# The mean of a convolution's LayerNorm: channel groups summed on VectorE, then one fp32 matmul

## The edit

The sum over the 32 groups is now formed by one `tensor_reduce` on VectorE, from bf16 into the fp32 tile `rstd`, which is otherwise written only later, in `conv_norm`. One matmul in fp32 against an fp32 copy of the block matrix replaces the first 32 matmuls of `stats`. The 32 matmuls over the squares stay. To make room, `tmph` moves into the arena.

```diff
-        tmph = sb("tmph", [128, 4, HL], F32)
+        blk32 = sb("blk32", [128, 128], F32)
...
+        tmph = arena[:, 0, 0:8 * HL].bitcast(F32).rearrange("p (a b) -> p a b", b=HL)
...
             def stats(k):
                 e.wait_ge(S["cvo"], 4 * k + 4)
                 bk = take("st", k, 0)
-                for gr in range(32):
-                    e.matmul(bk[:, 0:NV], lhsT=blk[:], rhs=cbf[:, gr, :], start=(gr == 0), stop=(gr == 31))
+                e.wait_ge(S["csum"], k + 1)
+                e.matmul(bk[:, 0:NV], lhsT=blk32[:], rhs=rstd[:], start=True, stop=True)
                 e.wait_ge(S["csq"], 4 * k + 4)
...
+            def conv_sum(k):
+
+                e.wait_ge(S["cvo"], 4 * k + 4)
+                if k > 0:
+                    e.wait_ge(S["cnorm"], k)
+                e.tensor_reduce(out=rstd[:], in_=cbf[:].rearrange("p g t -> p t g"), axis=AX.X,
+                                op=ALU.add).then_inc(S["csum"], 1)
...
+            e.tensor_copy(out=blk32[:].rearrange("p (a b) -> p a b", b=NC16), in_=blkf).then_inc(S["init"], 1)
...
             conv_out(0, 2)
             conv_out(0, 3)
+            conv_sum(0)
             pooled_out(0, 0)
...
                 for i in range(4):
                     conv_out(k, i)
+                conv_sum(k)
                 pooled_out(k, 0)
                 for i in range(mid):
                     residual(b, i)
```

More of the change, by code:

```diff
@@ L55 @@
     "init", "repi", "wconv", "bmask", "modcol", "rep", "gate", "bprow", "fold", "htm", "l_mv", "l_nm",
-    "ahv", "pooled", "cvo", "var", "rstd", "cnorm", "vh", "v", "yb", "ya", "opev", "f_mv", "f_rs", "f_nm", "f_t", "affd",
+    "ahv", "pooled", "cvo", "csum", "var", "rstd", "cnorm", "vh", "v", "yb", "ya", "opev", "f_mv", "f_rs", "f_nm", "f_t", "affd",
     "dchain",
```

## The computation

```python
# x: (4, 8192, 1024) float32
proj = h @ w_in + b_in                               # h = LN(x) * (1 + scale) + shift
v = glu_b[..., :512] * sigmoid(glu_b[..., 512:])
v = causal_depthwise_conv(v, w_dw, b_dw)             # width 31, 512 channels
v = silu(layer_norm(v) * ln_conv_g + ln_conv_b)      # mean and variance over the 512 channels
y_b = (v @ w_pw + b_pw) * silu(z_b)
y = concatenate([y_a, y_b]) @ w_out + b_out
out = LN_post(alpha * x + gate * y)
```

## The kernel as it stood

| what | value |
|---|---|
| time, median of 3 runs | 586.38 us (586.33 to 587.14) |
| the profiled execution, its own time | 588.63 us |
| its span (slowest core, core 5) | 587.1 us |
| spans of the eight cores | 580.7 to 587.1 us |
| mean granted TensorE clock, core 5 | 0.967 |
| TensorE matmul (PE) busy | 517.5 us, 88% |
| VectorE (DVE) busy | 369.5 us, 63% |
| ScalarE (ACT) busy | 294.4 us, 50% |
| GpSimd (POOL) busy | 339.3 us, 58% |
| the chain that ended last | PE 65%, DMA 10%, POOL 8%, DVE 6%, issue 6% |

### Its profile

The page is one execution under the profiler, slowest core; times in us unless marked ns, Lnnn a source line. Parts: engine busy times, 40 slices in busy tenths (PEclk is TensorE's granted clock), DMA queues, the critical chain, the costliest instruction groups (busy, mean ns, idle before and its releaser), DMA issues.

```text
span 587.1 us, 12738 instructions; the slowest of 8 cores (580.7 to 587.1 us)
## 1 busy us (share of the span) xinstructions
PE 517.5 (88%) x4130; PEld 269.9 (46%) x4130; DVE 369.5 (63%) x552; ACT 294.4 (50%) x393; POOL 339.3 (58%) x361
## 2 busy tenths in 40 slices
PE   0039998898999899999999999999999999998790
PEld 0034465346544455446544654465446544653340
DVE  2668645388289465676577558655765483557477
ACT  2342177454645438642965386446655565206240
POOL 7000032739758826882688467854785479338585
PEclk9997998988999999999999999999999999999795
DMA  8999999499521493349333943396238421652113
GB/s 142 191 176 153 193 228 202 96 178 212 226 36 62 124 240 120 76 140 229 133 73 114 218 175 73 96 199 211 37 115 190 132 37 73 188 210 37 73 67 148
DMA packets 68177, 82.51 MB, mean 141 GB/s; under 512 B 29937, under 2 KB 52081, under 8 KB 67986
## 3 DMA queue, kind: packets, MB, share of 16 engines
q1 hardware_dynamic: 58226, 66.03, 41.7%
q0 software_dynamic: 9888, 15.66, 17.6%
HBM read 64.57 MB, written 16.78 MB: 139 GB/s over the span
## 4 chain that ended last, share of the span: by engine, by line
PE 65%; DMA 10%; POOL 8%; DVE 6%; issue 6%; SPq 3%; ACT 2%; DVEq 0%; POOLq 0%; ACTq 0%
PE pF L411 33%; PE pF L480 16%; PE pF L433 6%; PE pF L456 4%; DMA wout<-w_out 3%; DMA ubuf<-wtab 2%; POOL wout L1238 2%; PE pF L482 2%; DMA v<-vsrc 2%; DMA xin<-x 2%; SPq L308 2%; SPq L314 1%; DVE arena L905 1%; POOL scr L1142 1%; PE pF L445 1%
## 5 line engine op out<-in xcount | busy, mean ns | idle before, releaser
L411 PE MATMUL pF<-hT,win 128*128 128x512 bf16 x1280 | 283.6, 381 | 0.7 <-DVE hT L991 0.7
L411 PEld LDWEIGHTS pF<-hT,win 128*128 128x128 bf16 x1280 | 125.1, 98 | 150.7 <-issue 4.4
L480 PE MATMUL pF<-wout,arena 128*128 128x512 bf16 x448 | 105.8, 379 | 0.0
L1142 POOL TENSOR_TENSOR scr<-ubuf 128x527 f32<-128x527 f32 x32 | 34.0, 1063 | 97.2 <-DVE arena L880 82.9
L1171 POOL TENSOR_TENSOR fball<-fball,gpbt 128x1024 f32<-128x1024 f32 x28 | 65.9, 2355 | 4.0
L480 PEld LDWEIGHTS pF<-wout,arena 128*128 128x128 bf16 x448 | 43.4, 98 | 51.4
L1169 POOL TENSOR_TENSOR fball<-fball,gpbt 128x1024 f32<-128x1024 f32 x28 | 66.0, 2357 | 1.7 <-ACT fball L669 1.4
L669 ACT ACTIVATE fball<-fball,fstat 128x1024 f32<-128x1024 f32 x28 | 34.6, 1239 | 45.0 <-POOL fstat L1131 45.0
L598 ACT ACTIVATE xn<-xin,lstat 128x1024 bf16<-128x1024 f32 x32 | 39.4, 1241 | 32.1 <-POOL lstat L1121 32.0
L880 DVE SCALAR_TENSOR_TENSOR arena<-scr,ubuf 128x512 bf16<-128x512 f32 x32 | 22.0, 688 | 49.2 <-POOL scr L1150 31.1
L840 DVE SCALAR_TENSOR_TENSOR vsrc<-pF,colt,arena 128x512 bf16<-128x512 f32 x32 | 35.9, 1139 | 26.5 <-PE pF L411 26.5
(11 more groups left out here) (131 smaller groups left out, 665.9 us busy)
## 6 DMA issues: line engine op xcount, KB each, us to landing
xin<-x SPq DMA_DIRECT2D x35, 512.0 KB, 8.0
fball<-x SPq DMA_DIRECT2D x28, 512.0 KB, 5.4
y<-fball SPq DMA_DIRECT2D x28, 512.0 KB, 2.8
win<-w_in POOLq DMA_DIRECT2D x5, 1024.0 KB, 52.5
v<-vsrc SPq DMA_DIRECT2D x64, 68.0 KB, 2.7
arena<-arena SPq DMA_DIRECT2D x64, 64.0 KB, 2.4
wout<-w_ada POOLq DMA_DIRECT2D x4, 512.0 KB, 17.9
arena<-w_ada POOLq DMA_DIRECT2D x4, 512.0 KB, 30.4
```

Of the source, the lines that this page charges most:

```text
L411: ins = e.matmul(bk[:], lhsT=win[:, kc, m * 128:(m + 1) * 128], rhs=hT[k % 2][:, kc, :], start=(kc == 0), stop=(kc == 7))
L480: e.matmul(bk[:], lhsT=lhs, rhs=wout[:, kc, h * 512:(h + 1) * 512], start=(kc == 0), stop=False)
L1142: ins = e.tensor_tensor(out=a[:, 1:W], in0=src[:, 1:W], in1=src[:, 0:W - 1], op=ALU.add)
```

## Timing with the edit

Change in run time: +0.3%.

The change took 588.49 us where the kernel before took 586.75 us, medians of 20 runs each. The ratio is 1.003 with a 95% interval of 1.0016 to 1.0044: slower by 0.9 to 2.6 us.

A forecast was written before the change was run, and what follows sets the result against it. TensorE's own stream was taken to bound the kernel from tile 2 on, with VectorE's delay reaching the end in tile 7: 586.4 - 3.4 (tiles 2 to 6) + 1.0 (tile 7) = 584.0 us, range 581.8 to 587.6.

The forecast's parts named there:

- The gain on TensorE in tiles 2 to 6: One fp32 matmul replaces 32 matmuls of 0.93 us: 0.5 to 0.8 us less per tile, about 3.4 us in all.
- the reduce stays hidden there: In tiles 2 to 6 VectorE's reduce costs nothing, behind four output groups and the za projection on TensorE.
- estimate for the fp32 matmul: On TensorE in each tile's statistics, the one fp32 matmul for the mean takes 0.15 to 0.45 us.
- The length of the reduce: VectorE's reduce over 2048 elements on each tile takes 2.4 us, from an elementwise pass of 2.31 us.
- the bad case: VectorE's reduce takes 4.4 us if a strided read costs twice; tile 7 then loses about 3.0 us.
- What the reduce costs in tile 7: A 2.4 us delay on VectorE shrinks to about 1.0 us over the residuals, and all of that reaches the end.
- Tiles 0 and 1 counted as nothing: These tiles are set by VectorE, GpSimd and DMAs in turn; no gain or loss was counted there.
- The forecast's way to a slower kernel: Reduce of 4.4 us or more also delays the tile 0, 1, 2 handover by 2 us: 588.9 us; slower's chance 0.15.

## Looking back

### Why the prediction was wrong

The forecast was 584.0 us and the kernel took 588.49, slower than before where faster was forecast. The main cause of the measured outcome is that tile 7, the last one, gave back what tiles 2 to 6 gained: 3.8 us from its convolution to its normalisation (19.9 us before, 23.7 us after, averages of the cores), against 3.9 us gained. Half of that is the reduce on VectorE, and half is a stop of TensorE for its next instructions, which the forecast didn't have at all.

**The gain on TensorE in tiles 2 to 6: right, a little small.** The forecast had 3.4 us in all. On the chain of waits 0.93 us of matmuls became 0.17 us, a tile went from 61.00 to 60.23 us, and five such tiles gained 3.9 us. That the reduce stays hidden there was right: with the reduce added alone to the kernel before, those tiles still took 61.0 us each. Its estimate for the fp32 matmul, 0.15 to 0.45 us, holds the 0.17 us measured.

**The length of the reduce: mis-sized.** The forecast took 2.4 us from an elementwise pass over as many elements (2.31 us), with 4.4 us as the bad case. It took 3.69 us. It reads `cbf` with 64 elements, 128 bytes, between neighbours of a sum. The Trainium skill, in "SBUF — State Buffer", section "Door 1: The DMA port swizzle", says that SBUF has lines of 16 bytes, and that each access that crosses to a new line pays a penalty. The 3.69 us against 2.31 us agree in direction; no run here changed the stride, so it isn't shown to be the cause.

**What the reduce costs in tile 7: right mechanism, mis-sized.** The forecast let a delay of 2.4 us shrink to 1.0 us, since each residual had waited a little for TensorE. With the reduce added alone, it took 3.67 us there, 1.8 us of which went into those waits, and the normalisation of tile 7 came 1.9 us later on every core. So the size was missed mainly by the reduce's length. That the whole of what is left reaches the end was right.

**Tiles 0 and 1 counted as nothing: wrong.** In tile 0 the chain of waits of the change runs through the reduce: 3.66 us, for which TensorE waited 2.8 us. From the convolution of tile 0 to that of tile 2 the two profiles of before took 119.2 and 119.8 us. The change, the kernel before with the reduce alone added, and the change with 76 repeated waits of TensorE left out took 120.5 to 120.6 us. That is about 1.1 us.

**The stop of TensorE: not in the forecast.** In tile 7's convolution TensorE stopped behind the 146th of 160 matmuls, for over 1.4 us on six of eight cores, waiting for nothing but its next instruction. TensorE's instructions come in packets of 256, and in the nine profiles of these kernels every stop of over 0.3 us that has no wait just ahead of it lies at 188 modulo 256 of its stream, and none elsewhere. A stop need not cost time: seven cores of the change have one in tile 1 as well, of up to 2.0 us, and yet tiles 0 and 1 took 120.5 us, where the kernel with the reduce alone, which has none in tile 1, took 120.6 us. The change takes 59 instructions out of each tile, and by tile 7 that puts a boundary near the end of the convolution, where 320 instructions pass in 4.9 us, and the earlier boundary near its start. Two runs show the place in the stream as cause. With 99 idle waits put ahead of TensorE's first work, and nothing else, the kernel before got the same stop at the same matmul, and took 593.64 us. With 76 repeated waits left out ahead of tile 7, the change lost the stop on all cores, and its ratio to before went from 1.003 (1.0016 to 1.0044) to 0.9996 (0.9976 to 1.0015). The stop costs 1.9 us on average. Such a place in a dense stretch isn't enough for a stop, though: in the kernel before with the 99 waits the convolutions of tiles 2 to 6 lie alike and had none, with DMA busy up to 0.98. What else makes a packet late stays open.

The Trainium skill, in "Runtime: NRT & Kernel Launch", section "Instruction fetch mechanics", says that the sequencer refills its instruction memory in blocks of 16 KiB, 256 instructions, and that crossing a boundary is mostly hidden. The traces agree on the size (36 packets of 16.4 KB for 9,204 instructions). They agree on "mostly" as well: most boundaries show no stop, but at those that do TensorE stood still for up to 5.0 us.

**The sum.** Over the cores' average: 3.9 us gained, 1.1 us lost in tiles 0 and 1, 1.9 us to the reduce in tile 7 and 1.9 us to the stop: 1.0 us slower. The time is that of the slowest core, though. In the runs of the change it lay 3.0 us over the cores' average, in those of before 2.0 and 2.3 us (two sets of runs), which adds 0.7 to 1.0 us. Together that makes 1.7 to 2.0 us, against 1.7 us measured. The change without the stop also has 3.0 us there, and 2.9 us if tile 7 is computed as before besides, with 32 matmuls and no reduce. That last kernel was the only one that beat before, with a ratio of 0.9977 (0.9963 to 0.9992). Why the cores of these kernels lie further apart was not found.

**The forecast's way to a slower kernel: near in time by luck.** It had 588.9 us, from a reduce of 4.4 us, 3.0 us lost in tile 7 and 2.0 us in tiles 0 to 2, against 2.5 us gained. The reduce took 3.69 us, cost 1.9 and 1.1 us there, and 3.9 us were gained: by these terms the cores' average would be 0.9 us faster than before.

### What to carry to other kernels

Work that moves from a busy engine to one with room is free only in tiles where something else is the chain. Price it in the first and the last tile by itself, with the length that the new instruction has for its own access pattern. Count what a change does to the length of a dense engine's instruction stream: if the profile shows idle time put down to "issue" inside a run of short matmuls, compute its place modulo 256, and try whether a few idle or spared instructions ahead of it move it, looking at every tile since each can gain a stop of its own. A change of under half a per cent can be made or unmade by this alone, and should be judged with the stops taken out.

### What the runs showed of the hardware that I had not expected

Idle instructions alone can cost 1.4%: 99 waits, placed where TensorE idled anyway, took the kernel before from 586.59 to 593.64 us.

A stop can also cost more than its own length. Behind the stop of 2.73 us in that kernel (core 0), eight matmuls of the output projection took 2.73 us and the next eight 2.57 us, where they take 1.89 us elsewhere. The windows view of that core shows the granted clock (the third number from the end) at 0.72 from 517 to 523 us and at 1.00 behind it, so TensorE was at the lower of its two levels, 1.2 GHz, for part of that stretch, just after the stop:

```profile
517.00:523.00 6.00, 6.00 (x33) 2.55 (x31) 2.67 (x4) 0.63 (x1) 2.12 (x2) 0.72 0.96 369
523.00:527.00 4.00, 4.00 (x28) 1.95 (x27) 2.98 (x5) 0.00 (x0) 0.00 (x0) 1.00 0.05 18
```

There the normalisation came 24.5 us behind the convolution and not 19.9 us, for a stop of 2.73 us. In the change the longest stop of tile 7 (core 7) had such a tail on TensorE as well. Its timeline and the window behind the stop:

```profile
507.88 0.59 PE L434 MATMUL pF<-v,wconv 128*128 128x64 bf16 x14 [2.82 <-issue]
508.30 3.22 PE L481 MATMUL pF<-wout,arena 128*128 128x512 bf16 x8
```

```profile
508.00:513.60 5.60, 5.60 (x31) 2.40 (x30) 4.79 (x3) 0.63 (x1) 0.00 (x0) 0.70 1.01 295
```

But it cost nothing more there: the normalisation came 24.7 us behind the convolution, 2.9 us over the 21.8 us without a stop. With the reduce VectorE comes to the residuals later than TensorE, and the slow matmuls are hidden behind it. Behind the stop of 2.66 us (core 4) eight matmuls took 1.89 us, and the granted clock was 1.00.
